# Reordering spatial gating, the q projection and the output gates in a two-phase encoder kernel

### What does this kernel compute?

```python
h = _rmsnorm(x, norm_g) * (1.0 + scale[:, None, :]) + shift[:, None, :]
p = h @ w_in
(q, k, v, z_gla, ra_f, ra_b, u, vs, z_gmlp, m_gla, m_gmlp) = _split_cols(p, IN_SPLITS)
...
o_fw = _gla_chunked(qh, kh, vh, laf, strict=False)
o_bw = flip(_gla_chunked(flip(qh), flip(kh), flip(vh), flip(lab), strict=True))
o = o_fw + o_bw
o = o * lax.rsqrt(jnp.mean(o * o, axis=-1, keepdims=True) + EPS) * gla_norm_g[None, :, None, :]
...
y_gla = (o * jax.nn.silu(z_gla)) @ w_br_gla

u = jax.nn.gelu(u, approximate=False)
vs = _layernorm(jax.nn.gelu(vs, approximate=False), gmlp_ln_g, gmlp_ln_b)
...
sg = jnp.einsum('gts,bnsgc->bntgc', gmlp_ws, vs) + gmlp_bs.T[None, None, :, :, None]
y_gmlp = (u * sg * jax.nn.silu(z_gmlp)) @ w_br_gmlp

merged = jax.nn.sigmoid(m_gla) * y_gla + jax.nn.sigmoid(m_gmlp) * y_gmlp
return x + gate[:, None, :] * (merged @ w_out)      # then a final rmsnorm
```

### Which lines change?

In phase 1 TensorE does the q projection (`fm(b, Wqk, h, 0)`) ahead of both spatial products (`sg`). The last multiplication of the gating is split off as `gate_prod`; that of the second half moves to the next step, behind the multiplication that makes the forward k, and the store of the result moves with it. In phase 2 `residual` is split into its gate multiplication (`wo_gate`) and its addition, the two gate products of the attention branch are put between these, and the pairs a and d change places in the merge-gate products, with the order of two later products.

```diff
@@ -342,6 +342,8 @@
                         sb_store(q, 0)
                     e.wait_ge(d_kf, q + 1)
                     e.dma_start(out=qks[g], in_=flat(qk)).then_inc(st_qk, 16)
+                    e.wait_ge(d_sg, 2 * q + 2)
+                    e.dma_start(out=prs[g], in_=flat(prodT)).then_inc(st_pr, 16)
                 if s + 2 < NST:
                     e.wait_ge(d_xn, s + 2)
                     x_load(s + 2)
@@ -392,9 +394,6 @@
                 if s == NST - 1:
                     e.wait_ge(p_v, 2 * NST)
                     w_load(Wv, W_BM, W_BM)
-                if s < NST:
-                    e.wait_ge(d_sg, 2 * s + 2)
-                    e.dma_start(out=prs[g], in_=flat(prodT)).then_inc(st_pr, 16)
                 if s == NST - 1:
                     e.wait_ge(p_k, NST)
                     w_load(Wqk, W_O, W_O)
@@ -619,16 +618,16 @@
                     e.wait_ge(a_v, 2 * s + 1)
                     pe_kv(e, q, 0)
                 if s < NST:
+                    if s == 0:
+                        e.wait_ge(ld_wqk, 16)
+                    e.wait_ge(a_zm, 2 * s + 1)
+                    fm(b, Wqk, h, 0).then_inc(p_q, 1)
                     if s + 1 < NST:
                         e.wait_ge(d_h, s + 2)
                     e.wait_ge(d_vsn, 2 * s + 2)
                     if s == 0:
                         e.wait_ge(b_wsb, 1)
                     sg(d, 0)
-                    if s == 0:
-                        e.wait_ge(ld_wqk, 16)
-                    e.wait_ge(a_zm, 2 * s + 1)
-                    fm(b, Wqk, h, 0).then_inc(p_q, 1)
                     if q >= 0 and has_kv(q, 1):
                         e.wait_ge(d_T, n_kv(q))
                     else:
@@ -759,13 +758,13 @@
                     tm(c, Wst, h, 1).then_inc(r_zg, 1)
                     if s == 0:
                         e.wait_ge(ld_w2[W_ML], 16)
-                    e.wait_ge(v_og, 2 * s + 1)
-                    fm(a, Wvs, h, 0).then_inc(r_ml, 1)
                     if j >= 0:
                         e.wait_ge(v_wo, 2 * j + 2)
                     else:
                         e.wait_ge(v_T, 2)
-                    fm(d, Wvs, h, 512).then_inc(r_ml, 1)
+                    fm(d, Wvs, h, 0).then_inc(r_ml, 1)
+                    e.wait_ge(v_og, 2 * s + 1)
+                    fm(a, Wvs, h, 512).then_inc(r_ml, 1)
                     e.wait_ge(v_og, 2 * s + 2)
                     for k in range(2):
                         for kc in range(8):
@@ -779,10 +778,10 @@
                     if s == 0:
                         e.wait_ge(ld_w2[W_BG], 16)
                     e.wait_ge(b_ml, 2 * s + 1)
+                    fm(d, Wu, h, 512).then_inc(r_mm, 1)
+                    e.wait_ge(b_ml, 2 * s + 2)
                     e.wait_ge(b_ot, s + 1)
                     fm(a, Wzm, ogT, 0).then_inc(r_bg, 1)
-                    e.wait_ge(b_ml, 2 * s + 2)
-                    fm(d, Wu, h, 512).then_inc(r_mm, 1)
                     e.wait_ge(b_mm, 2 * s + 1)
                     fm(c, Wzm, ogT, 512).then_inc(r_bg, 1)
                     if s == 0:
@@ -989,7 +988,7 @@
                         else:
                             e.wait_ge(st_qk, 16 * NST)
                             e.wait_ge(p_kt, NST)
-                        e.activation(out=tl[n][:], in_=P[(a, d)[n]][:, :], func=AF.Tanh, scale=0.5).then_inc(b_ml, 1)
+                        e.activation(out=tl[n][:], in_=P[(d, a)[n]][:, :], func=AF.Tanh, scale=0.5).then_inc(b_ml, 1)
                     e.wait_ge(r_ot, s + 1)
                     if s >= 1:
                         e.wait_ge(r_bg, 2 * s)
@@ -1135,6 +1134,8 @@
                         scalar=lngT[:, m:m + 1], in1=BB[:, m:m + 1, :].broadcast_to([128, 2, 128]),
                         op0=ALU.mult, op1=ALU.add)
                 ins.then_inc(d_sp, 1)
+
+            def gate_prod(s, n):
                 e.wait_ge(d_sp, 2 * s + n + 1)
                 if s >= 1:
                     e.wait_ge(st_pr, 16 * s)
@@ -1160,6 +1161,7 @@
                                     ).then_inc(d_ra, 1)
                 if q >= 0:
                     mults(q, ((KF, 0, C[0][:, :, 1:65], d_kf),), d)
+                    gate_prod(q, 1)
                 if s < NST:
                     stats(s, 0)
                     decay(s, 0)
@@ -1193,6 +1195,7 @@
                 if s < NST:
                     gu_zm(s, 0)
                     gating(s, 0)
+                    gate_prod(s, 0)
                     gu_zm(s, 1)
                     e.wait_ge(p_q, s + 1)
                     e.wait_ge(a_E, 2 * s + 2)
@@ -1232,13 +1235,15 @@
                     e.tensor_tensor(out=T[:], in0=P[d][:, :], in1=T[:], op=ALU.add).then_inc(v_T, 1)
                 e.wait_ge(v_T, n_state(s, k) + 1)
 
-            def residual(j, k):
-                r = (2 * j + k) % 4
+            def wo_gate(j, k):
                 e.wait_ge(r_wo, 2 * j + k + 1)
-                e.wait_ge(ld_x[r], 16 * (j // 2 + 1))
                 e.wait_ge(ld_gB, 16 * (j // PER + 1))
                 e.wait_ge(v_mrg, 2 * j + k + 1)
                 e.tensor_tensor(out=tmm[k][:], in0=P[(c, d)[k]][:, :], in1=gateB, op=ALU.mult).then_inc(v_wo, 1)
+
+            def residual(j, k):
+                r = (2 * j + k) % 4
+                e.wait_ge(ld_x[r], 16 * (j // 2 + 1))
                 e.wait_ge(v_wo, 2 * j + k + 1)
                 e.tensor_tensor(out=xt2[r], in0=tmm[k][:], in1=xt2[r], op=ALU.add).then_inc(v_xr, 1)
 
@@ -1279,11 +1284,17 @@
                         add_T(s, 1)
                         scale_T(s + 1, 0)
                 if j >= 0:
+                    wo_gate(j, 0)
                     residual(j, 0)
+                if s < NST:
+                    gate_o(s, 0)
+                if j >= 0:
+                    wo_gate(j, 1)
+                if s < NST:
+                    gate_o(s, 1)
+                if j >= 0:
                     residual(j, 1)
                 if s < NST:
-                    gate_o(s, 0)
-                    gate_o(s, 1)
                     for n in range(2):
                         e.wait_ge(r_bg, 2 * s + n + 1)
                         e.wait_ge(b_ml, 2 * s + n + 1)
```

### What does the profiler show before the change?

How to read it: one execution, slowest core, us unless ns; L and a number is a source line. 1 busy time by engine, 2 the same in 40 slices (tenths; PEclk the granted TensorE clock), 3 DMA queues, 4 the chain that set the end, 5 groups by cost and what they waited for, 6 DMA issues and landing times.

```text
span 1600.7 us, 29856 instructions; the slowest of 8 cores (1589.2 to 1600.7 us)
## 1 busy us (share of the span) xinstructions
PE 1467.1 (92%) x11411; PEld 1073.7 (67%) x11492; DVE 934.4 (58%) x1377; ACT 821.9 (51%) x1205; POOL 32.6 (2%) x60
## 2 busy tenths in 40 slices
PE   4849979999999999999699999999999999999996
PEld 0337647777777777777477667777777766777674
DVE  1237838888887888888534554435544445544454
ACT  1235627777776777666335444455443454444551
POOL 1100000000000000000000000000000000000000
PEclk8879989999999999999899999999999999999998
DMA  9993535555554533226942332313333133322211
GB/s 259 184 166 102 174 107 157 143 149 146 152 148 137 152 119 113 106 80 245 297 145 90 132 132 80 114 72 126 132 110 116 65 121 132 130 82 82 98 53 53
DMA packets 63853, 208.16 MB, mean 130 GB/s; under 512 B 10134, under 2 KB 12182, under 8 KB 57822
## 3 DMA queue, kind: packets, MB, share of 16 engines
q1 hardware_dynamic: 48304, 184.77, 32.3%
q0 software_dynamic: 15408, 21.47, 9.9%
HBM read 158.99 MB, written 79.18 MB: 149 GB/s over the span
## 4 chain that ended last, share of the span: by engine, by line
PE 71%; DVE 14%; DMA 6%; issue 4%; ACT 2%; another core or an unknown queue 1%; DVEq 0%; SPq 0%; POOL 0%; ACTq 0%; POOLq 0%
PE ps L655 28%; PE ps L523 16%; PE ps L516 12%; PE ps L648 8%; DMA W<-w_ada 3%; DMA W<-w_in 2%; DVE tmm L1241 2%; DVE hT L1117 2%; DVE wsT L1252 2%; DVE tmm L1260 1%; DVE vsn L1187 1%; DVE T L1232 1%; PE ps L545 1%; PE ps L772 1%
## 5 line engine op out<-in xcount | busy, mean ns | idle before, releaser
L523 PE MATMUL ps<-hT,W 128*128 128x256 bf16 x3072 | 352.7, 275 | 14.3 <-DMA W<-w_in 11.9
L523 PEld LDWEIGHTS ps<-hT,W 128*128 128x128 bf16 x3072 | 300.8, 98 | 59.6 <-issue 15.5
L655 PE MATMUL ps<-hT,W 128*128 128x256 bf16 x2048 | 231.4, 273 | 17.9 <-DVE wsT L1252 17.9
L516 PE MATMUL ps<-W,hT 128*128 128x512 bf16 x976 | 225.8, 385 | 18.4 <-DMA W<-w_in 11.6
L655 PEld LDWEIGHTS ps<-hT,W 128*128 128x128 bf16 x2048 | 198.6, 98 | 47.8 <-issue 25.3
L1290 DVE SCALAR_TENSOR_TENSOR qk<-qk,ps 128x1024 f32<-128x1024 f32 x32 | 39.1, 1222 | 284.6 <-PE ps L655 284.6
L516 PEld LDWEIGHTS ps<-W,hT 128*128 128x128 bf16 x1024 | 98.8, 99 | 130.7 <-issue 27.5
L648 PE MATMUL ps<-W,vb 128*128 128x512 bf16 x496 | 113.3, 382 | 9.3 <-DVE T L1232 5.9
L648 PE MATMUL ps<-W,hT 128*128 128x512 bf16 x495 | 113.3, 382 | 6.6 <-DVE tmm L1260 6.4
L655 PE MATMUL ps<-Cf,W 128*128 128x256 bf16 x1024 | 117.0, 273 | 0.0
L837 ACT ACTIVATE vb<-ps 128x1024 bf16<-128x1024 f32 x32 | 32.7, 1023 | 148.6 <-PE ps L516 148.6
(11 more groups left out here) (161 smaller groups left out, 2260.1 us busy)
## 6 DMA issues: line engine op xcount, KB each, us to landing
xt<-x SPq DMA_DIRECT2D x32, 512.0 KB, 4.9
s_qk<-qk SPq DMA_DIRECT2D x16, 1024.0 KB, 4.8
xt<-s_qk SPq DMA_DIRECT2D x16, 1024.0 KB, 4.9
W<-s_wst SPq DMA_DIRECT2D x6, 2048.0 KB, 10.4
W<-w_ada SPq DMA_DIRECT2D x8, 1024.0 KB, 18.8
W<-w_in POOLq DMA_DIRECT2D x4, 2048.0 KB, 46.2
s_hts<-hT SPq DMA_DIRECT2D x16, 512.0 KB, 2.8
s_v<-vb SPq DMA_DIRECT2D x16, 512.0 KB, 2.8
```

Source lines behind the costliest of these rows:

```text
L516: ins = e.matmul(P[pr][:, H[n]], lhsT=h[:, kc, k * 128:(k + 1) * 128], rhs=W[:, kc, H[n]], start=(kc == 0), stop=(kc == 7))
L523: ins = e.matmul(P[pr][:, m * ST:(m + 1) * ST], lhsT=W[:, kc, c0 + m * 128:c0 + (m + 1) * 128], rhs=h[:, kc, :], start=(kc == 0), stop=(kc ...
L655: ins = e.matmul(P[pr][:, m * ST:(m + 1) * ST], lhsT=W[:, kc, c0 + m * 128:c0 + (m + 1) * 128], rhs=h[:, kc, :], start=(kc == 0), stop=(kc ...
```

### How fast was the old version?

| | |
|---|---|
| time, median of 3 | 1601.37 us (1601.34 to 1601.38) |
| profiled execution | 1602.22 us; span of its slowest core 1600.7 us |
| cores' spans | 1589.2 to 1600.7 us |
| TensorE matmul busy | 1467.1 us (92%) |
| VectorE busy | 934.4 us (58%) |
| ScalarE busy | 821.9 us (51%) |
| chain that ended last | TensorE 71%, VectorE 14%, DMA 6% |

### Faster or slower?

New time over old: 0.996, so close to no change.

The changed kernel takes 0.996 of the time before (95% interval 0.9944 to 0.9975), about 6.4 us (4.0 to 9.0) less of 1602 us; its median over 19 runs is 1598.0 us beside 1604.0 us before. It is a little faster, by the difference of two larger effects. The two medians hold a few disturbed runs that the ratio leaves out, so the ratio is the measure. Most of these agree within 0.1 us; a few, as where the second sequence begins, are off by 0.3 us or more.

The account below looks back on a forecast made before the run. The prediction took TensorE to bound both phases, so only its waits and other engines' lateness matter. From 1601.4 us it took 17 us for phase 2 and added 19 us for phase 1: 1603 us, range 1594 to 1611.

Parts of the forecast that it names:

- The phase-2 mechanism: Phase 2, merge-gate products: the pair filled first needs only the output-gate product, freed about 1.2 us earlier, just covering TensorE's 1.1 us wait.
- The phase-2 term: Phase 2, 16 steps: TensorE's 1.1 us wait per step for VectorE's first gate product goes, saving 16 to 17 us.
- The phase-1 mechanisms: Phase 1, per step: TensorE idles about 0.5 us more before the q projection and waits about 0.9 us at the decay product.
- The phase-1 term: Phase 1: some 14 full steps each lose 1.4 us, 19 us in all, less small waits absorbed.
- 14 x 1.4 = 19 us, less small waits absorbed: Phase 1: the loss over some 14 full steps from the Silu and decay-product waits, entered in the sum as 19 us.
- The sum: Whole kernel: 1601.4 - 17 + 19 = 1603 us, a draw; faster 0.27, same 0.36, slower 0.37.
- The moved gating product: Phase 1, VectorE: moving it takes 1.3 us from the chain between gating and k multiply, leaving 12.6 us.

### Why was the prediction right in its mechanisms and wrong in its sum?

**What made the time.** The kernel takes 0.996 of the time before because the new phase 2 takes 1.30 us out of each of its steps (49.55 to 48.25 us) and the new phase 1 puts only 1.02 us into each of its full ones (40.84 to 41.86 us). With phase 2 changed alone the kernel took 0.9877 of the time before, 19.7 us less; the phase-1 part gave 13.3 us of that back. With TensorE's old order put back in phase 1 alone, and all else changed, it took 0.9863.

**The phase-2 mechanism: right, but the change does it twice.** TensorE waited, ahead of its merge-gate products, for VectorE's first gate product (`gate_o`). The prediction said that this wait goes since the pair filled first now needs only the output gate multiplication (`wo_gate`), which frees it about 1.2 us earlier, just enough. The wait is gone. Counted from the start of the product of TensorE ahead, the pair was free after 4.60 us (1199.57 to 1204.17) and is now free after 3.05 (1205.85 to 1208.90), 1.55 us earlier, while TensorE itself is ready after 3.46. But the exchange of pairs alone took a step to 48.26 us, and VectorE's new order alone to 48.25 us. With the old order the second output gate multiplication ended at 1201.28 us, before TensorE was ready at about 1203.0 (1199.57 + 3.46); and in the old pairs VectorE's first gate product, with two 1.23 us operations ahead of it gone, is early as well. Neither part needs the other, but for the first of the 16 steps: it has no step before it, and VectorE was late there because it waited 3.87 us itself for ScalarE's factor of the norm. TensorE's wait of 0.90 us there goes with the exchange of pairs, and with VectorE's order alone 0.54 us are left.

**The phase-2 term: 16 to 17 us forecast, 19.7 measured.** The step that failed was to take the wait at the 1.1 us that the list of waits gives. Between the starts of the merge-gate products and of the product ahead of them there were 4.75 us, and now 3.46: 1.29 us less. The step lost 1.30 us, and 16 such steps are 20.8 us. (The interval of the 19.7, 16.7 to 22.9, would not by itself rule out 17; the steps do.) The list counts idle time from the modelled end of the matmul ahead, and groups that follow each other without a wait overlap there: one of 32 matmuls is listed as 3.65 us, and the next starts after 3.49 (530.10 to 533.59 us in the changed kernel); the group ahead of the merge-gate products is listed as 3.62 us and followed after 3.46. So the stall cost its listed idle time, 1.13 us, and that overlap of about 0.16 us. TensorE: Matmul & The Clock Gate in the Trainium skill ("Wait — 56ns, not 53.3ns?") gives a start of a matmul of N columns every N / 2.4 GHz + 2.5 ns at the upper clock; worked out from it, an estimate for 32 of 256 columns is 3.49 us. The trace agrees with 3.49 us, at a granted clock of 1.00, the 2.4 GHz level.

**The phase-1 mechanisms: right.** The prediction named two. First, the q projection needs the Silu that ends just when the old order had done the first spatial product, so that product no longer fills the wait: about 0.5 us a step. The projection starts 1.81 us after the product for the state ahead of it in both kernels (528.29 to 530.10 now, 518.63 to 520.44 before), and the spatial product of 0.45 us is now done later instead. With one ScalarE exponential of 1.04 us left out ahead of the Silu, the listed wait fell from 1.21 to 0.25 us and the step to 40.91 us, so it is ScalarE's chain. In it stands a table load of 1.28 us right ahead of the Silu (517.97 to 519.25 us). ScalarE: Activation LUTs in the Trainium skill ("What ACT_TABLE_LOAD costs") gives about 1283 ns and a drain of about 1380 ns besides. The trace agrees on the load; a drain of that length is not seen, as the exponential before ends at 517.95 us and the Silu starts at 519.27, and for this kernel the trace decides. Second, VectorE's chain starts later (its gating 6.08 us after the product for the state, not 3.37), and its multiply of the forward k holds up the decay product of TensorE in the next step: 0.9 us forecast, 1.32 - 0.46 = 0.86 measured. With VectorE's second product of gelu(u) and silu(z), 1.2 us, put ahead of the gating and so out of that chain, this wait went away.

**The phase-1 term: 19 us forecast, 13.3 measured.** The step that failed is "14 x 1.4 = 19 us, less small waits absorbed", 14 full steps at a loss of 1.4 us each: the absorbed part was named and entered as next to nothing (14 x 1.4 is 19.6). A step lost 0.45 + 0.86 = 1.31 us and got 0.30 back in two waits right behind the new one: from the decay product to the next product of vs it is 0.87 us, not 1.03, and from the u products to the first v product 6.99 us, not 7.13. In the kernel before, the first of these products started 0.15 us after ScalarE's Gelu had ended, and the second 0.14 us after VectorE's addition to the state; in the changed kernel TensorE comes 0.85 and 0.72 us after these ends, so nothing is left to wait for. With that product of gelu(u) and silu(z) moved, which took the stall of 0.86 us away, the step fell by 0.58 us only, because those two came back (1.03 and 7.11 us). There are also only 12 full steps of this kind, not 14: the first is bound by the loading of weights, the third by the products that make the gate, and the second lost only 0.44 us. Read from the starts, the 12 steps together lost 11.6 us, and with the second 12.1; the rest of the 13.3 is less than the some 4 us by which the two ratios leave it open.

**The sum.** The two errors, 3 us too little gain and 6 us too much loss, have the same sign, so neither hid the other, and the forecast of a draw at 1603 us was too high. The median of 1598.0 us lies in the stated range, but the ratio's interval, 0.9944 to 0.9975, lies wholly below 1: the kernel is faster, to which the prediction gave 0.27. The 13.3 us were taken as a difference of the two ratios, so they cannot test the sum; the steps can. 16 x 1.30 us less and 12.1 us more make 8.7 us less, within the measured 4.0 to 9.0, so no other mechanism is needed, though one that cost up to some 4 us more would not be seen.

**The moved gating product** that the prediction only subtracted from VectorE's chain is harmless by itself: with TensorE's old order a step with it takes 40.83 us, and 40.84 without.

### What carries over to other kernels?

Moving a product ahead of another only helps if what it needs itself is there: the wait for hT that the old order met ended at 519.89 us and the Silu that the new order meets at about 520.25, and the product put behind also started another engine's chain 2.7 us later. Where a forecast is the difference of two terms of 15 to 20 us, size a stall by the starts of the groups around it in both places, not by the listed idle time, and read the small waits just behind a new stall, as they are what it will absorb. When a change has several parts, run each alone: here either half of the phase-2 part was enough, and the change without the new place of the q projection takes 0.9863 of the time before, where the whole takes 0.996.

### What was not expected of the hardware?

Listed idle time of TensorE understates a stall by about 0.16 us here (1.13 us listed, 1.29 us between starts), since a group of 32 matmuls is listed as 3.65 us but followed after 3.49 us. That is 2.6 us over 16 steps, most of the miss in phase 2.
